# A hybrid mixer before a mixture of experts: input half reordered, depthwise channels three on VectorE and one on ScalarE with GpSimd

## The diff under test

The host lays out x, the input weights and the output weights contiguously for each partition, and the jobs come in another order (ga and gb in turn, then k, q, v, z) through three weight buffers; x comes in two halves and the first four jobs in loads of their own. The first four jobs multiply x times the gain without the norm, and VectorE multiplies their results by it. The convolution buffers hold 24 blocks of 16 rows with each block's past ahead of it, so that a tap of 384 rows is one instruction. VectorE makes all 31 taps of depthwise groups 0, 1 and 2; for group 3 ScalarE makes the first tap and 30 products, and GpSimd adds them. VectorE forms all four u. ScalarE squares x, makes the last qkv tap from the bank and squares for the lengths, which are turned first and summed by VectorE. The gram products are put between the z projections, the last v pair after the first tile's chain, and the layer norm's sums into the inverse's first level. In the diff, long runs of removed lines that stand in the kernel above are cut.

```diff
...
-C_Z, C_BA, C_GLU = 1536, 2048, 2056
-CHUNKS = (None, None, 0, 512, 1024, C_Z)
+C_COLS = {"q": 0, "k": 512, "v": 1024, "z": 1536, "ga": 2056, "gb": 2568}
+C_BA = 2048
+JOBS = [(kind, c) for c in range(CC) for kind in ("ga", "gb")] + [(kind, c) for kind in "kqvz" for c in range(CC)]
+NJ = len(JOBS)
+JQ, JZ = 2 * CC, 2 * CC + QC
+NCHUNK = NJ // 4
+AHEAD = 12
...
+JOB_BANK = [0, 1, 2, 3, 6, 7, 0, 1, 2, 3, 6, 7, 0, 1, 2, 3, 0, 1, 2, 3, 0, 1, 6, 7]
+DW_STEPS = []
+for i_ in range(0, 12 + DW * CC):
+    DW_STEPS += [(c, i_ - AHEAD * c) for c in range(CC - 1) if 0 <= i_ - AHEAD * c < DW]
+NORM_BANK = (4, 6, 7)
+GRAM_BANK = (4, 0, 4)
+N_STAGED = CC + 1
+def taken(j):
+    return 2 + j - 3 if j < JQ else (6 + 3 * (j + 1 - JQ) if j < JZ else 6 + 3 * QC + j + 1 - JZ)
...
-def put_u(engine, c, done):
-    engine.tensor_tensor(ux3[:, c, DW - 1:US], zs3[:, c, 0:TP], oT3[:, c, 0:TP], ALU.mult).then_inc(done, 1)
...
 @block.sync
 def _(sp):
-    sp.dma_start(hT3, xT.rearrange("(k p) t -> p k t", p=P)).then_inc(s_xT, 16)
+    half = KD * T // 2
+    sp.dma_start(hT[:, 0:half], xT[:, 0:half]).then_inc(s_xT, 16)
+    sp.dma_start(hT[:, half:], xT[:, half:]).then_inc(s_xT2, 16)
+    for j in range(4):
+        sp.dma_start(wjob[0][:, j], w_in[:, j * KD * P:(j + 1) * KD * P].rearrange("p (k n) -> p k n", k=KD))\
+          .then_inc(s_job0[j], 16)
...
-    load_win(0)
-    sp.dma_start(gff[:, 0:KD * 8].rearrange("p (k n) -> p k n", k=KD),
-                 w_in[:, C_BA:C_BA + 8].rearrange("(k p) n -> p k n", p=P),
-                 allow_slow_non_contiguous=True).then_inc(s_ba_in, 16)
+        sp.dma_start(wbuf[i % 3], w_in[:, i * KD * 512:(i + 1) * KD * 512]).then_inc(s_win[i % 3], 16)
     load_win(1)
+    load_win(2)
+    sp.dma_start(mats[:, P:len(MATS) * P], consts[:, P:len(MATS) * P]).then_inc(s_cst, 16)
+    sp.dma_start(cst[:], consts[:, len(MATS) * P:]).then_inc(s_cst, 16)
+    sp.dma_start(s_smp.rearrange("p (b v) -> p b v", v=P), state_gdn.rearrange("b h k v -> k (b h) v"))\
+      .then_inc(s_state, 16)
+    for n in TILES:
+        src = x_prompt[n * P:(n + 1) * P, :] if n < 2 else x_sample
+        sp.dma_start(xt3[:, n, :], src).then_inc(s_xt, 16)
+    sp.dma_start(gff[:, :], g_ffn.partition_broadcast(P)).then_inc(s_gff, 16)
+    for i in range(3, NCHUNK):
+        sp.wait_ge(s_proj, 4 * (i - 2))
+        load_win(i)
+    for a in range(2):
+        sp.wait_ge(s_proj, 4 * (NCHUNK - 2 + a))
+        sp.dma_start(wbuf[a], w_out[:, a * KD * 512:(a + 1) * KD * 512]).then_inc(s_win[a], 16)
...
-    pool.memset(ux3[:, :, 0:DW - 1], 0.0).then_inc(s_ext, 1)
-    pool.memset(qx3[:, :, 0:QW - 1], 0.0).then_inc(s_ext, 1)
+    pool.memset(ux3[:, :, 0, 0:DW - 1], 0.0).then_inc(s_ext, 1)
+    pool.memset(ux3[:, :, 1, 0:DW - 1 - TS], 0.0).then_inc(s_ext, 1)
...
+        pool.tensor_copy(qx3[:, c, NBP:, 0:QW - 1], hq[:, c]).then_inc(s_ext, 1)
...
+        pool.wait_ge(s_uh, 2 * (c + 1))
+        pool.tensor_copy(ust4[:, c], ux3[:, c, NBP - 1:, TS:]).then_inc(s_st, 1)
+    for k in range(DW - 1):
+        pool.wait_ge(s_prd, k + 1)
+        if k == 0:
+            pool.wait_ge(s_tap0, 1)
+        else:
+            pool.wait_ge(s_padd, k)
+        ins = pool.tensor_tensor(cb3[:, CC - 1], cb3[:, CC - 1], prod[k % 3], ALU.add)
+        ins.then_inc(s_padd, 1)
+    pool.wait_ge(s_evac, taken(JZ - 1))
+    pool.tensor_copy(qst4, qx3[:, :, NBP - 1:, TS:]).then_inc(s_st, 1)
...
+    for k in range(KD):
+        act.wait_ge(s_xT if k < KD // 2 else s_xT2, 16)
+        act.activation(sq3[:, k], hT3[:, k], ACT.Square).then_inc(s_sq, 1)
...
+    def first_sigmoid(c):
+        act.wait_ge(s_evd, 2 * c + 2)
+        act.activation(oT3[:, c], oT3[:, c], ACT.Sigmoid, bias=col("b_glu", CC + c)).then_inc(s_evac, 1)
+    def pasts(c):
+        act.wait_ge(s_u, c + 1)
+        act.activation(ux3[:, c, 1:NBP, DW - 1 - TS:DW - 1], ux3[:, c, 0:NBP - 1, DW - 1:], ACT.Copy).then_inc(s_uh, 1)
+        act.activation(ux3[:, c, 2:NBP, 0:DW - 1 - TS], ux3[:, c, 0:NBP - 2, UE - (DW - 1 - TS):], ACT.Copy)\
+           .then_inc(s_uh, 1)
...
+            c = QKV_ORDER[j - JQ]
+            act.activation(qx3[:, c, :, QW - 1:], by_block(ps), ACT.Copy).then_inc(s_evac, 1)
+            act.activation(qx3[:, c, 1:NBP, 0:QW - 1], by_block(ps)[:, 0:NBP - 1, TS - QW + 1:], ACT.Copy).then_inc(s_evac, 1)
+            act.activation(qkv3[:, c], ps, ACT.Copy, scale=col("conv", (QW - 1) * QC + c)).then_inc(s_evac, 1)
+    def silu(i):
+        c = QKV_ORDER[i]
+        act.wait_ge(s_cv, i + 1)
+        act.activation(qkv3[:, c], qkv3[:, c], ACT.Silu).then_inc(s_silu, 1)
...
     def products(count):
-        for k in range(made[0], min(made[0] + count, N_PROD)):
+        c = CC - 1
+        for k in range(made[0], min(made[0] + count, DW - 1)):
             if k >= 3:
                 act.wait_ge(s_padd, k - 2)
-            two_parts(s_prd, 2 + k % 2, 1 + k // 2, prod[k % 3], func=ACT.Copy)
+            act.activation(by_block(prod[k % 3]), ux3[:, c, :, k + 1:k + 1 + TS], ACT.Copy,
+                           scale=col("dw", (k + 1) * CC + c)).then_inc(s_prd, 1)
         made[0] += count
-    def silu(c):
...
+    first_sigmoid(0)
+    act.wait_ge(s_ext, 3 + CC + QC)
+    pasts(0)
+    first_sigmoid(1)
+    pasts(1)
+    evac(4)
+    evac(5)
+    evac(6)
+    pasts(2)
+    evac(7)
+    pasts(3)
+    act.wait_ge(s_uh, 2 * CC)
+    act.activation(by_block(cb3[:, CC - 1]), ux3[:, CC - 1, :, 0:TS], ACT.Identity, scale=col("dw", CC - 1),
+                   bias=col("b_dw", CC - 1)).then_inc(s_tap0, 1)
+    act.wait_ge(s_bag, 3)
+    act.activation(beta, bl_, ACT.Sigmoid).then_inc(s_bae, 1)
+    act.activation(e1_, ab_, ACT.Exp, scale=-1.0).then_inc(s_bae, 1)
+    act.activation(ea[:, 0:H], col("a_log", 0, H), ACT.Exp).then_inc(s_bae, 1)
+    act.wait_ge(s_bag, 4)
+    act.activation(l1_, e1_, ACT.Ln).then_inc(s_bae, 1)
+    evac(8)
     products(3)
...
+    evac(9)
+    products(3)
+    evac(10)
+    products(3)
+    silu(0)
+    silu(1)
     act.wait_ge(s_cs, 1)
     act.activation(ec, bank[5][:, 32:44], ACT.Exp).then_inc(s_cse, 1)
     act.activation(ed, bank[5][:, 64:76], ACT.Exp).then_inc(s_cse, 1)
     act.activation(gc, bank[5][:, 32:44], ACT.Copy).then_inc(s_cse, 1)
-    for c in range(NN, QC):
-        silu(c)
-    evac(JZ)
-    evac(JZ + 1)
+    evac(11)
+    products(3)
+    evac(12)
+    products(3)
+    silu(2)
+    silu(3)
+    evac(13)
+    products(3)
+    lengths(0, lt_)
+    evac(14)
+    products(3)
+    silu(4)
+    silu(5)
+    length_roots(0, rk)
+    evac(15)
+    products(3)
+    evac(16)
+    products(3)
+    silu(6)
+    silu(7)
+    evac(17)
+    products(3)
+    lengths(1, mt_)
+    evac(18)
+    length_roots(1, rq)
+    evac(19)
+    silu(8)
+    silu(9)
+    decay_exps(0)
+    evac(20)
+    evac(21)
+    silu(10)
+    silu(11)
+    decay_exps(1)
+    evac(22)
+    evac(23)
+    decay_exps(2)
...
         dve.wait_ge(s_dve, order.inc(ins))
-    dve.wait_ge(s_xT, 16)
+    dve.wait_ge(s_par, 16)
     for k in range(KD):
-        dve.tensor_tensor(sq3[:, k], hT3[:, k], hT3[:, k], ALU.mult).then_inc(s_sq, 1)
+        dve.wait_ge(s_xT if k < KD // 2 else s_xT2, 16)
...
+    def first_taken(j):
+        kind, c = JOBS[j]
+        dve.wait_ge(s_proj, j + 1)
+        dve.tensor_tensor((zs3 if kind == "ga" else oT3)[:, c], bank[JOB_BANK[j]][:, 0:T], rB, ALU.mult).then_inc(s_evd, 1)
+    def put_u(c):
+        dve.wait_ge(s_evac, c + 1 if c < 2 else taken(2 * c + 1))
+        if c < 2:
+            dve.wait_ge(s_evd, 2 * c + 1)
+        dve.scalar_tensor_tensor(ux3[:, c, :, DW - 1:], by_block(zs3[:, c]), col("b_glu", c), by_block(oT3[:, c]),
+                                 ALU.add, ALU.mult).then_inc(s_u, 1)
...
+    made = [0]
+    at_step = {}
+    def tap(out, src, w, key, last, done, bias=None):
+        if bias is not None:
+            ins = dve.tensor_scalar(out, src, w, bias, ALU.mult, ALU.add)
+        else:
+            if key in at_step:
+                dve.wait_ge(s_dve, at_step[key])
+            ins = dve.scalar_tensor_tensor(out, src, w, out, ALU.mult, ALU.add)
+        if last:
+            ins.then_inc(done, 1)
+        else:
+            at_step[key] = order.inc(ins)
+    def dw(count):
+        for c, j in DW_STEPS[made[0]:made[0] + count]:
+            if j == 0:
+                dve.wait_ge(s_ext, 3 + CC + QC)
+                dve.wait_ge(s_uh, 2 * (c + 1))
+            tap(by_block(cb3[:, c]), ux3[:, c, :, j:j + TS], col("dw", j * CC + c), ("dw", c), j == DW - 1, s_dwc,
+                col("b_dw", c) if j == 0 else None)
+        made[0] += count
+    def conv_qkv(i):
+        pair = QKV_ORDER[i:i + 2]
+        dve.wait_ge(s_evac, taken(JQ + i + 1))
+        for j in range(QW - 1):
+            for c in pair:
+                tap(by_block(qkv3[:, c]), qx3[:, c, :, j:j + TS], col("conv", j * QC + c), ("qkv", c), j == QW - 2, s_cv)
+    def length_sums(g, squares, x):
+        dve.wait_ge(s_qsq, NT * (g + 1))
+        for n in TILES:
```

(154 more changed lines are left out.)

328 lines of the change are left out of this document (76 added, 252 removed).

## What the kernel has to compute

```python
h = rms_norm(x, g_mix)                                   # x: 256 prompt rows and 8 streams of 16 rows, 1024 wide
proj = h @ w_in                                          # splits into qkv (1536), z (512), beta and decay (4 + 4), glu (1024)
qkv = silu(causal_dwconv(concat(qkv_hist, qkv), w_conv_qkv))      # 4 taps, 1536 channels
q, k = l2_normalize(q) * 128 ** -0.5, l2_normalize(k)    # per head of 128
beta, g = sigmoid(b_beta), -exp(a_log) * softplus(a_dec + dt_bias)
o, s_new = gated_delta_chunked(q, k, v, g, beta, s0)     # products of k with k and q with k (gram), a triangular inverse
o = rms_norm(o, w_onorm) * silu(z)
ga, gb = split(glu + b_glu)
u = ga * sigmoid(gb)
c = causal_dwconv(concat(glu_hist, u), w_dw) + b_dw      # 31 taps, 512 channels: four groups of 128
c = silu(layer_norm(c, ln_g, ln_b))
x = x + concat(o, c) @ w_out
x = x + moe(rms_norm(x))                                 # 32 experts, top 4, clamped SwiGLU
y = rms_norm(x)                                          # new states of q/k/v, u and S are outputs too
```

## Where the time went without the edit

| what | before |
|---|---|
| median of the runs | 1351.34 us |
| the profiled execution's own time | 1354.15 us |
| its span in the trace | 1352.3 us |
| TensorE busy | 1242.5 us (92%) |
| VectorE, ScalarE, GpSimd busy | 415.9, 224.0, 166.5 us |
| bytes moved | 433.70 MB, mean 321 GB/s |
| rate in most slices of the expert part | 421 to 422 GB/s |
| mean granted TensorE clock | 0.96 |

### Profiler output for the unedited kernel

The page is one execution under the profiler, slowest core; times in us unless marked ns, Lnnn a source line. Parts: engine busy times, 40 slices in busy tenths (PEclk is TensorE's granted clock), DMA queues, the critical chain, the costliest instruction groups (busy, mean ns, idle before and its releaser), DMA issues.

```text
span 1352.3 us, 15961 instructions
## 1 busy us (share of the span) xinstructions
PE 1242.5 (92%) x5947; PEld 603.2 (45%) x5947; DVE 415.9 (31%) x867; ACT 224.0 (17%) x448; POOL 166.5 (12%) x153
## 2 busy tenths in 40 slices
PE   3997598989989999999999999999999999997997
PEld 1564366985644343443433334343443433433342
DVE  3497835332334212222121322022222132221214
ACT  0116733431310110101101010010001000000002
POOL 1089703406400000000000000000000000000000
PEclk8998699979889999999999999999999999999899
DMA  9312122000699999999999999989999999999994
GB/s 320 96 63 71 55 84 78 1 1 12 251 376 402 420 422 422 422 422 422 422 422 422 421 421 422 421 309 417 422 422 422 422 422 421 422 422 421 421 421 172
DMA packets 72758, 433.70 MB, mean 321 GB/s; under 512 B 8752, under 2 KB 14256, under 8 KB 23472
## 3 DMA queue, kind: packets, MB, share of 16 engines
q1 hardware_dynamic: 68544, 424.08, 76.7%
q10 hardware_dynamic: 3376, 6.03, 1.3%
q0 software_dynamic: 800, 3.08, 0.8%
HBM read 428.50 MB, written 4.65 MB: 320 GB/s over the span
## 4 chain that ended last, share of the span: by engine, by line
PE 60%; DMA 26%; DVE 5%; POOL 3%; issue 3%; ACT 1%; SPq 1%; ACTq 0%; DVEq 0%; POOLq 0%
DMA ring<-in_w_gate_up 24%; PE bank L1650 21%; PE bank L1670 10%; PE bank L1336 5%; PE bank L1618 5%; PE bank L1632 4%; PE bank L1543 3%; PE bank L1745 2%; DMA win<-in_w_in 2%; POOL ring L366 2%; DVE qkvc L890 1%; SPq L428 1%; POOL cb L494 1%; PE bank L1423 1%; PE bank L1778 1%
## 5 line engine op out<-in xcount | busy, mean ns | idle before, releaser
L1650 PE MATMUL bank<-ring,win 128*64 128x512 f32 x1984 | 443.6, 597 | 21.0 <-DMA ring<-in_w_gate_up 20.4
L1650 PEld LDWEIGHTS bank<-ring,win 128*64 128x64 f32 x1984 | 138.7, 137 | 308.7 <-issue 235.8
L1189 DVE TENSOR_SCALAR win<-bank 128x512 f32<-128x512 f32 x33 | 22.8, 691 | 685.6 <-PE bank L1650 651.4
L1670 PE MATMUL bank<-ring,win 128*64 128x512 f32 x992 | 222.1, 601 | 0.0
L1336 PE MATMUL bank<-hT,win 128*128 128x384 f32 x384 | 133.8, 511 | 22.7 <-DMA win<-in_w_in 10.1
L1670 PEld LDWEIGHTS bank<-ring,win 128*64 128x64 f32 x992 | 69.0, 138 | 139.8 <-issue 138.1
L1336 PEld LDWEIGHTS bank<-hT,win 128*128 128x128 f32 x384 | 76.5, 201 | 77.8 <-issue 17.9
L1618 PEld LDWEIGHTS bank<-win,qkvc 128*128 128x128 f32 x816 | 96.5, 196 | 13.9 <-issue 12.6
L789 ACT ACTIVATE win<-win 128x512 f32<-128x512 f32 x33 | 20.8, 630 | 488.6 <-DVE win L1189 488.6
L1618 PE MATMUL bank<-win,qkvc 128*128 128x128 f32 (+1 forms) x816 | 100.6, 281 | 1.2 <-DVE win L1082 1.2
L1632 PE MATMUL bank<-win 128*128 128x512 f32 (+1 forms) x204 | 95.0, 601 | 2.3 <-DVE xt L1183 1.5
(11 more groups left out here) (283 smaller groups left out, 966.8 us busy)
## 6 DMA issues: line engine op xcount, KB each, us to landing
ring<-in_w_gate_up SPq DMA_DIRECT2D x256, 1024.0 KB, 22.5
ring<-in_w_down SPq DMA_DIRECT2D x128, 1024.0 KB, 21.0
win<-in_w_in SPq DMA_DIRECT2D x4, 2048.0 KB, 8.2
win<-in_w_in SPq DMA_DIRECT2D x4, 1024.0 KB, 18.0
win<-in_w_out SPq DMA_DIRECT2D x2, 2048.0 KB, 9.3
out_ss<-ring POOLq DMA_DIRECT2D x1, 2048.0 KB, 11.8
hT<-in_xT SPq DMA_DIRECT2D x1, 1536.0 KB, 10.1
out_y<-xt SPq DMA_DIRECT2D x3, 512.0 KB, 2.7
```

The source lines that it names most:

```text
L1650: mm = pe.matmul(bank[half][a * BLK:(a + 1) * BLK], xs[:, k], ring[:, c:c + 512], start=False, stop=(k == KD - 1), skip_group_check=True)
L1670: mm = pe.matmul(bank[7][a * BLK:(a + 1) * BLK], actT[:, (k % 4) * P + (k // 4) * BLK:][:, 0:BLK], ring[:, c:c + 512], start=(k == 0), sto ...
```

## On the chip

The kernel now needs 3.8% less time.

| what | before | after |
|---|---|---|
| median | 1352.75 us (four runs beside the changed kernel) | 1301.58 us (1300.97 to 1303.80, four runs) |
| ratio | 1 | 0.9624, 95% interval 0.9599 to 0.9650 |
| span of the profiled execution | 1352.3 us | 1299.2 us |
| first job on TensorE | 29.36 us | 10.78 us |
| first gram product | 194.74 us | 137.50 us |

The kernel is 3.8% faster. Between the two profiled spans lie 53.1 us. The gram products start 57.2 us earlier, but the first level of the inverse only 48.9 us, so 8.3 us are lost in between. The experts start 50.5 us earlier (1.5 us are won back), and the expert part itself is 2.7 us shorter. First the changed kernel's page: busy time of the engines, and the chain that ended last.

A forecast was written before the change was run, and what follows sets the result against it. The prediction took VectorE's taps and GpSimd's additions to bound the mixer ahead of an unchanged expert part. Gram start 70 us earlier, about 3 us given back: 1351 - 67 = 1284 us, range 1264 to 1304 us.

The forecast's parts named there:

- Faster by several per cent, because the mixer is a serial stretch ahead of a part that does not change: Whole kernel: expert part from 386.5 us stays, mixer savings come off the end; faster by over 0.5% given 0.96.
- VectorE and GpSimd working one after the other: Ahead of the gram products: fully serial work of both engines, gram start near 142 us, time about 1300 us.
- gram starts near 125 us: Mixer up to the first gram product: first tap, VectorE's taps, small work, delay and silu; start 70 us earlier.
- 28 + 63 + 12 + 14 = 117 us: Up to the last q pair: first tap 28, 117 VectorE taps 63, small work about 12, VectorE delay 14 us.
- the 8 us for silu, turning and lengths: Between the last q pair and the gram products: silu, turning and lengths add 8 us.
- The quarrel of VectorE and GpSimd: Ahead of the gram products: VectorE's taps slow beside GpSimd's 30 additions, charged as 14 us of VectorE delay.
- The 1.3 us per addition: Depthwise group 3: each of GpSimd's 30 additions takes 1.3 us where VectorE works too.
- the 1268 us that it names for hidden additions: Whole kernel, favourable case: GpSimd's additions are hidden and the time is about 1268 us.
- GpSimd held for 26.5 us before: Kernel before, ahead of the grams: GpSimd's 26.5 us product ends just as VectorE's 105 taps end; VectorE gets it.
- The forecast's rival, dense runs that hold the additions: Ahead of the grams: dense VectorE runs hold additions, gram start near 205 us, time 1362 us; slower given 0.02.
- The first tap at 28 us: Kernel start: x and first job land by about 10 us; squares, root, reciprocal, eight scalings follow; tap at 28 us.
- 3 us given back behind the gram start: Behind the gram start: layer norm sums in the inverse's first level and the last v pair cost about 3 us.

## Looking back

### Why the prediction was right, and where it was wrong

**Faster by several per cent, because the mixer is a serial stretch ahead of a part that does not change: right.** The expert part took 963.1 us after 965.8 us; all else came off ahead of it. The forecast was 1284 us with a range of 1264 to 1304 us, the time was 1301.58 us. It lies inside the range, 17.6 us above the likeliest value and 2.4 us below the upper end. That end had been given to VectorE and GpSimd working one after the other (gram start near 142 us, time near 1300 us). That did not happen. The number landed there for another reason, TensorE's own work, and that it lies inside the range is in this part luck.

**The main cause of the gain: TensorE waits less ahead of the inverse.** Up to the first level of the inverse both kernels make the same 24 projection jobs. Before, TensorE's first job began at 29.36 us, and up to 228.5 us it idled 33.2 us (199.2 us less 166.0 us of work). After, it began at 10.78 us and up to 179.6 us idled 10.4 us (168.8 less 158.4). That is 18.6 us of start, 22.8 us of idle time and 7.5 us of work, 48.9 us of the 53.1 us. The largest item of the work that went is the lengths of q and k: 10.9 us of products with one column before, 3.0 us of turning after. The same 24 jobs took 133.8 us before and 129.7 us after, at a granted clock of 0.89 and 0.95 of full speed over the stretch. Against that, 5.3 us of sums of squares lie inside the stretch only after.

**What of the change brought that, as far as it was isolated.** Contiguous layouts together with the loads of x, constants and states taken off ScalarE's issue list, in the kernel before, moved the first job from 29.4 to 21.5 us and took 9.3 us off the time. The layouts alone made it 6.1 us slower. Going back to two instructions per tap in the changed kernel cost 14.5 us. The gated units on VectorE, in the kernel before, took 8.0 us off. Making the first jobs wait for the norm again, in the changed kernel, moved the gram start by 3.8 us and the time by less than can be told apart. These do not add up by themselves, since each was measured with the rest of the one or the other kernel around it, and neither the new order of the jobs and lists nor the new issue list without the layouts was tried alone.

**The step that failed: "gram starts near 125 us", reckoned as VectorE's taps plus GpSimd's delay.** It started at 137.3 us. TensorE's own work was never summed. The chain of waits of the kernel before had the number: 38.38 us for 112 rows, and a job is 16 rows (eight products of two rows each), so 5.5 us a job. In the changed kernel an undisturbed job took 5.2 us. Twenty jobs are 104 us, with the sums of squares (5.3 us), the gate columns (7.8 us), decay sums (1.5 us) and turnings (3.0 us) 121 us, from a start at 10.8 us: 132 us at the least. Of the 5 us above that, 2.2 us are TensorE's wait ahead of the first turning; the other 3 us go with jobs that ran at a lower granted clock (0.50 of full speed, 1.2 GHz, from 62 to 70 us). Leaving out GpSimd's additions moved the gram start by 2.9 us only (4 us if that run's later first jobs are allowed for), and 7.1 us of useless products on TensorE, put behind the first turning, moved it by 10.4 us and the time by 10.6 us. VectorE itself was nearly on the forecast: it ended the last q pair at 122.2 us, where the sum's terms give 28 + 63 + 12 + 14 = 117 us. But the 8 us for silu, turning and lengths left out two v jobs (10.3 us) that TensorE makes between the second turning and the gram; that stretch took 15.1 us.

**The quarrel of VectorE and GpSimd: its size nearly right, its place wrong.** The forecast charged 14 us to the gram start, without a working. VectorE did lose 17.2 us, but nearly all of it beside TensorE's work. The 1.3 us per addition was a mean of 40 with one addition in it that was held for 11.0 us; the other 39 took 1.0 us on average, and the 30 of the changed kernel 1.11 us. With the 14 us taken out, the forecast's sum gives 1270 us and not the 1268 us that it names for hidden additions; they were nearly hidden, and the time was still 1301.58 us. For the same reason the changed kernel with all 31 taps of the fourth group on VectorE (1302.81 us, ratio 0.9604) can't be told from the changed kernel as it is (0.9624): the split into three groups on VectorE and one on ScalarE and GpSimd is neither a gain nor a loss. The Trainium skill, "SBUF — State Buffer", section "Who interferes with whom", says that a VectorE instruction with two SBUF inputs contends with a GpSimd instruction that reads SBUF; the trace agrees, 12 such taps took 11.13 us beside the additions and 7.06 us without them.

**GpSimd held for 26.5 us before: seen rightly, but moving the held product does not by itself end the holding.** The forecast read that a GpSimd product waited for the end of VectorE's run of 105 taps, and the change gives it to VectorE. With the product moved to VectorE in the kernel before, the next GpSimd instruction, an addition, was held for 17.8 us instead, and 8.0 us went all the same. With two instructions per tap in the changed kernel one was held for 13.6 us, with one instruction per tap none for more than 1.37 us. The forecast's rival, dense runs that hold the additions, was a live one: in the changed kernel, putting the second instruction per tap back was enough to bring it on. Why is not shown, as the two-instruction form also ran elsewhere without holding an addition. The same page of the Trainium skill, section "SBUF: two separate sides", says that of a VectorE instruction with two SBUF inputs and a GpSimd instruction that reads SBUF, whichever starts first has the shared pair for the whole instruction and the other blocks. The traces show more than that, a block that lasted through a run of many instructions of at most 0.48 us each in the case of 26.5 us, and here the measurement decides.

**The first tap at 28 us: it came at 34.1 us.** The root stood at 24.1 us, behind job 0 and the sums of squares on TensorE. TensorE waited for VectorE's chain only once behind that, for 2.2 us ahead of the first turning, so hardly more than these 2.2 us can have been lost by it.

**3 us given back behind the gram start: it was 6.8 us up to the experts.** From gram start to the first level of the inverse it took 33.8 us before and 42.1 us after, and four z jobs (20.7 us) stand there instead of two. Putting all four behind the third gram brought nothing (ratio 0.9643 against 0.9624); they are TensorE's work in either place. The saving ahead of the gram start is overstated by the two jobs that moved behind it.

**2.7 us saved in the expert part** was not forecast, and its cause stays open.

In the sum: 12.8 us too much ahead of the gram start and 3.8 us too little given back, less the 2.7 us of the expert part, are the 14 us by which the profiled spans (53.1 us) fall short of the 67 us.

### What to carry to other kernels

When work is reordered so that an engine's waits go, sum the work of every engine up to the same point, TensorE's first, and take the largest as the floor; check by one row how many lines of the trace one product makes. Look at how close the next engine stands, too: here 0.12 us more for each of VectorE's taps, and the addition that was then held, cost 14.5 us. Contention between two engines costs what it adds to the engine that sets the pace, here 3 to 4 us of 17.2 us; leave it out in a run before paying to avoid it. When loads get larger pieces, look at which engine issues them: an engine with work of its own early in the kernel can be late for it by the issuing.

### What the runs showed of the hardware that was not expected

- A GpSimd instruction was held through a whole run of VectorE instructions that take two SBUF inputs, 26.5 and 11.0 us in the kernel before, 17.8 and 13.6 us in two others, where VectorE alternated a 256-wide and a 128-wide instruction on two channel groups or more. The same form also took turns with GpSimd: 36 such instructions took 29.09 us beside additions with a median of 1.05 us, in the kernel before with the gated units on VectorE. Where VectorE used one 384-wide instruction per tap, the two took turns and no addition exceeded 1.37 us, but a copy on GpSimd took 2.69 us beside six taps, where others like it took 0.41 us. What lets GpSimd in was not found; the number of independent instructions between two that depend on each other changes along with the width.
- Issuing the two loads of x kept ScalarE for 13.38 us in the kernel before and for 25.23 us with contiguous layouts of the loads beside them, although fewer packets moved (2912 in the first 40 us, 8576 before).
- The granted clock fell to 0.50 of full speed (1.2 GHz) behind products 8 wide, with TensorE busy throughout: from 62 to 70 us in the changed kernel, and with the gate columns made a second time again from 110 to 117 us (0.53). In that run it was also at 0.50 before the added products began, behind a wait of 3.36 us. The four jobs behind took 22.78 us instead of 20.81 us. But with z behind the grams, where nothing small was added, the same four jobs took 22.50 us, with the clock at 0.65 from 106 to 110 us, behind a wait of 2.71 us, so the loss is not the small products' alone.
